# Moving four steps in TensorE's order of work in the first stage of a two-layer hybrid trunk kernel

### Which function is being tuned?

```python
mod = (silu(cond) @ mod_w[l] + mod_b[l])[:, None, :]
sh1, sc1, g1, sh2, sc2, g2 = split(mod, 6, axis=-1)
h = rms(x, norm_g[l, 0]) * (1 + sc1) + sh1
# layer 0: one projection, a gated linear recurrence (HGRN2) and attention (GQA) side by side
z = h @ w_in
qa, zf, zb, ia, ga, qb, kb, vb = split(z, ...)
...
chunk_state = einsum('bhnjk,bhnjv->bhnkv', kc * exp(b_last - b), vc)   # per chunk of 64 tokens
s_fin, s_prev = scan(lambda s, xs: (xs.dec * s + xs.upd, s), s0, ...)
o_inter = einsum('bhnik,bhnkv->bhniv', qc * exp(b), s_prev)
...
x = x + g1 * out
x = x + g2 * moe(rms(x, norm_g[l, 1]) * (1 + sc2) + sh2)               # 16 experts
# layer 1: a long convolution (Hyena) in place of recurrence and attention, then the same experts
```

### What does the change do?

In the list, the early half of the second projection is split: quarters 0 to 2 stay where they were, and the last quarter goes behind blocks 1 and 3 of `mod`. Block 8 changes places with the last chunk states. No instruction is added or removed.

```diff
-SCHED += [("early", 0), ("early", 1), ("R", 1), ("R", 3), ("rest", 1)]
+SCHED += [("early", 0, (0, 1, 2, 3)), ("early", 1, (0, 1, 2)), ("R", 1), ("R", 3), ("rest", 1), ("early", 1, (3,))]
 for _j in range(7):
     for _c in range(4):
         SCHED += [("proj", _j, _c)] + _GAPS.get((_j, _c), [])
         if _j >= 3 and _c < 2:
             SCHED += [("RS"[_c], _j + 1)]
-SCHED += [("U", 1, 1), ("R", 8), ("sc", 1), ("S", 8), ("R", 9), ("ex1",), ("S", 9), ("o",), ("oss", 0), ("sc", 0),
+SCHED += [("R", 8), ("U", 1, 1), ("sc", 1), ("S", 8), ("R", 9), ("ex1",), ("S", 9), ("o",), ("oss", 0), ("sc", 0),
...
-                    early_half(a[0], (0, 2, 1, 3))
+                    early_half(a[0], (0, 2, 1, 3), a[1])
```

### What did one profiled run look like?

One profiled execution on the slowest core, in us unless ns is written; L12 is line 12 of the kernel. 1 busy time (PEld: TensorE's weight loads), 2 busy tenths in 40 slices (PEclk: granted clock), 3 DMA queues, 4 the chain that ended last, 5 costly groups with the idle time before them and its releaser, 6 DMA issues.

```text
span 857.8 us, 13351 instructions
## 1 busy us (share of the span) xinstructions
PE 818.7 (95%) x5760; PEld 511.7 (60%) x5760; DVE 284.1 (33%) x587; ACT 176.4 (21%) x308; POOL 38.0 (4%) x67
## 2 busy tenths in 40 slices
PE   4999999899999999999999999999899999999997
PEld 3777777787643555345436888788654554455534
DVE  2155533513731212111113844581542121121213
ACT  4056013511411101111013111300411111110111
POOL 4100000020200000000000000000120000000000
PEclk8999999999999999999999999999899999999999
DMA  9999866685699999999999969457489999999991
GB/s 342 370 316 368 303 231 236 238 308 200 219 390 424 420 425 424 421 426 424 427 415 386 381 213 334 148 180 310 162 332 422 424 424 421 424 422 425 425 418 61
DMA packets 69221, 292.54 MB, mean 341 GB/s; under 512 B 4017, under 2 KB 6182, under 8 KB 48628
## 3 DMA queue, kind: packets, MB, share of 16 engines
q1 hardware_dynamic: 67156, 289.70, 85.6%
q10 hardware_dynamic: 1248, 1.08, 0.5%
q0 software_dynamic: 768, 1.04, 0.4%
HBM read 290.10 MB, written 1.70 MB: 340 GB/s over the span
## 4 chain that ended last, share of the span: by engine, by line
PE 86%; DVE 8%; DMA 4%; ACT 1%; issue 1%; SPq 0%; DVEq 0%
PE ps L1955 25%; PE ps L1983 12%; PE ps L2093 6%; PE ps L1931 6%; PE ps L1535 5%; PE ps L1998 4%; PE ps L1599 4%; PE ps L1721 3%; PE ps L1807 3%; PE ps L1593 3%; PE ps L1574 3%; DMA ring<-in_moe_w_up 3%; PE ps L2089 1%; DVE xT L1205 1%; DVE hs L1175 1%
## 5 line engine op out<-in xcount | busy, mean ns | idle before, releaser
L1955 PE MATMUL ps<-ring,arena 128*64 128x512 f32 x832 | 223.6, 593 | 3.4 <-DMA ring<-in_moe_w_up 1.8
L1955 PEld LDWEIGHTS ps<-ring,arena 128*64 128x64 f32 x832 | 72.3, 137 | 111.1 <-issue 107.9
L1983 PE MATMUL ps<-ring,arena 128*64 128x512 f32 x512 | 113.4, 595 | 1.1 <-ACT arena L856 1.1
L1983 PEld LDWEIGHTS ps<-ring,arena 128*64 128x64 f32 x512 | 36.2, 137 | 66.4 <-issue 63.1
L1326 DVE SCALAR_TENSOR_TENSOR arena<-ps,arena 128x256 f32<-128x256 f32 x32 | 20.0, 666 | 153.1 <-PE ps L1955 153.1
L2093 PE MATMUL ps<-hs,ring 128*128 128x256 f32 x320 | 70.3, 380 | 0.0
L2093 PEld LDWEIGHTS ps<-hs,ring 128*128 128x128 f32 x320 | 60.5, 190 | 9.3 <-issue 1.4
L1931 PE MATMUL ps<-arena 128*128 (+1 forms) x512 | 60.0, 275 | 0.0
L1931 PEld LDWEIGHTS ps<-arena 128*128 128x128 f32 x512 | 58.4, 192 | 0.4 <-issue 0.4
L1955 PE MATMUL ps<-hs,arena 128*64 128x512 f32 x128 | 56.3, 593 | 0.0
L1535 PE MATMUL ps<-ring,csil 128*32 128x128 f32 x1536 | 50.9, 290 | 4.1 <-DVE arena L967 4.1
(11 more groups left out here) (312 smaller groups left out, 873.7 us busy)
## 6 DMA issues: line engine op xcount, KB each, us to landing
ring<-in_moe_w_up SPq DMA_DIRECT2D x64, 1024.0 KB, 15.8
ring<-in_moe_w_down SPq DMA_DIRECT2D x64, 1024.0 KB, 13.1
ring<-in_mod_w SPq DMA_DIRECT2D x24, 2048.0 KB, 12.9
ring<-in_moe_w_gate SPq DMA_DIRECT2D x20, 2048.0 KB, 13.2
hs<-in_moe_w_gate SPq DMA_DIRECT2D x8, 2048.0 KB, 15.2
ring<-in_hy_in_w SPq DMA_DIRECT2D x6, 2048.0 KB, 14.3
ring<-in_ab_in_w SPq DMA_DIRECT2D x4, 2048.0 KB, 12.7
arena<-in_moe_w_gate SPq DMA_DIRECT2D x4, 2048.0 KB, 15.0
```

The costliest lines, as they stand in the source:

```text
L1955: ins = mm(bank(4 + w)[e * 64:e * 64 + 64, :], xg[:, k, e * 64:e * 64 + 64], weights[:, k, :], start=(k == 0), stop=(k == KD - 1))
L1983: ins = mm(bank(6 + half)[e * 64:e * 64 + 64, :], hidT[:, f, e * 64:e * 64 + 64], down_unit(n + 4 + e)[:, f, half * 512:half * 512 + 512], ...
```

### How fast was the old version?

| | |
|---|---|
| median of three runs | 861.23 us |
| the three runs | 857.7, 861.23, 861.66 us |
| the profiled execution (given by its span alone) | 857.8 us |
| mean granted TensorE clock in it | 0.988 |
| TensorE busy with matmuls | 818.7 us (95%) |
| VectorE busy | 284.1 us (33%) |
| ScalarE busy | 176.4 us (21%) |
| HBM traffic | 340 GB/s over the span, 424 in the long even stretches of the expert stages |

### What did the forecast say?

TensorE was taken to set the end where the change acts, pausing twice for VectorE; 1.7 + 2.8 = 4.5 us, less what other waits absorb, about 4 us, gave 857.2 us, range 853.5 to 860.8.

### Faster or slower?

The kernel now needs 0.62% less time.

The changed kernel took 854.71 us (median of six runs, 854.18 to 857.38) against 860.51 us for the kernel before in the same comparison: a ratio of 0.9938, 95% interval 0.9921 to 0.9956. So the change makes the kernel faster, by 5.3 us (3.8 to 6.8) in the first comparison and 4.2 us (2.8 to 5.6) in the second, as the ratios have it. Single executions of one kernel lie up to 6 us apart (856.74 to 862.77 us for the kernel before).

What follows compares the result with a forecast made beforehand.

Steps and rivals of the forecast that it cites:

- The first pause: TensorE's 1.71 us wait behind blocks 1 and 3: the moved quarter, 1.76 us, fills it almost exactly; gain 1.7 us.
- The second pause: TensorE's 1.46 us wait before the last chunk states: block 8 starts there at full clock, takes 1.96 us.
- It saves 2.5 to 3 us: Second pause: of 1.46 + 3.10 us, this much is saved by moving block 8, if the clock stays up.
- If the low clock only moves: Second pause: the low clock reappears elsewhere, and 1 to 1.5 us of the saving there are lost.
- The gain travels to the end: Scores, recurrence output, attention and weight stream follow: 4.5 us, less what other waits absorb, about 4 us.
- The strongest opposite case: Later low clock through scores and recurrence output (3.3 us), block 3's weights 2 us late: about 862.5 us; slower by over 0.5%: 0.05.

Runs made afterwards that it cites:

- second pair of traces: Both kernels run again unchanged, for a second trace of each: changed kernel 856.31 us against 860.79 us, ratio 0.9951.

### Why was the prediction right in its sum and wrong in one of its terms?

The main cause of the measured gain is that two pauses of TensorE, in which it waited for VectorE, were given products that needed nothing of that VectorE work. The first pause lay behind blocks 1 and 3 of `mod` (a block is a run of 64 matmuls on the conditioning vectors), the second ahead of the last chunk states of the recurrence. The first is worth 1.73 us: the stretch around it takes 33.45 us in all four traces that have its old order and 31.71 to 31.72 in all four that have the new one. The second is worth 1.69 us where traces at full clock are compared. Together they make 3.4 of the 5.3 us (3.8 to 6.8) and 4.2 us (2.8 to 5.6) that two comparisons measured.

The remaining 1.9 and 0.8 us are open. The second interval contains 3.4 us, the first doesn't. Part of the rest can be the granted clock of TensorE: of 44 timed executions of the kernel before, 12 had a mean clock of 0.987 or 0.988 and took 862.0 us on average, the other 32 took 859.6, and none of 16 executions of the changed kernel was below 0.990. As an estimate from these times, having none of them would be worth about 0.6 us (12/44 of 2.4). It isn't shown: the kernel before with its second pause filled with products of zeros had none below 0.991 in eleven executions and still took 860.13 us, against 860.01.

- *The first pause: 1.7 us by moving one quarter of an early half, products of a projection that need nothing of these blocks, behind blocks 1 and 3.* Right. The stretch from the first product of the first two projections to their end became 1.73 and 1.74 us shorter in two pairs of traces (each kernel was traced twice). The wait was gone, and the weights of the blocks had landed in time. With this change alone the kernel took 857.64 against 860.01 us, by the ratio of the runs 2.6 us less (1.3 to 3.8).
- *The second pause: block 8, moved into it, takes 1.96 us and runs past VectorE by about 0.4 us.* Right: 1.96 us, and 0.6 us past. With this change alone the kernel took 858.13 against 860.01 us, 2.4 us less (1.1 to 3.7).
- *It saves 2.5 to 3 us, of which 1.1 us because block 8 no longer runs at a low clock.* This is the term that was mis-sized; it went into the sum at 2.8 us, although its own figures give 2.6 (1.46 + 3.10 - 1.96). In the old order with the clock up, the stretch from the chunk states ahead of the pause to block 9 takes 8.07 us (traced with only the first pause closed); in the new order it takes 6.38 (traced in the changed kernel twice, and with only block 8 moved). The order itself is therefore worth 1.69 us: the 1.46 us of the pause, and about 0.2 us where the chunk states and the scores of attention now overlap. The other part, 1.63 us in the first pair of traces, is clock, and it was larger there than the 1.1 us counted, since the scores behind block 8 had also run below full clock (2.48 us in place of 2.00). One trace had been read as a property of the kernel: with only the first pause closed the same 1.46 us of waiting stood in the trace, and block 8 behind it took 1.95 us.
- *If the low clock only moves, 1 to 1.5 us is lost.* This reserve is what the second pair of traces shows, at 1.6 us. The old order lost 1.65 us behind the second pause, at a granted clock of 0.53; the new order kept that stretch at 1.00 and lost 1.63 us in block 13 and behind it, at 0.66. The changed kernel's lead over the kernel before was 5.10 us at block 13 and 3.47 us at the output projection. In the first trace of the changed kernel the fall came in the attention products and block 12, and cost 1.1 us net of a slack of 2.0 us in front of block 13, where TensorE waits for VectorE at full clock. In the trace of the old order with its pause filled with zeros the clock stayed up all the way from there to the output projection, and 1.6 us were lost at a fall in layer 1's expert stage instead.
- *The gain travels to the end, since the weight stream waits for free buffers.* Right. In the first pair the lead was 5.12 us at the output projection and 5.46 us at layer 1's first norm, with the whole expert stage of layer 0 between them, and the loads of expert weights were issued as much earlier (at 204.72 us in the kernel before, at 199.60 in the changed one). In the second pair the lead was 3.47 and 3.26 us, and these loads were issued 3.47 us earlier (203.79 and 200.32).
- *857.2 us, 4 us less than before.* Measured: 854.71 us (5.8 us less by the medians), then 856.31 us (4.5 us less). That 4 us lies so near both is partly luck: 1.1 us of it was a low clock of one execution, and the runs show 3.4 us for the two places, a clock part that differs from execution to execution, and a rest that is open.

The strongest opposite case, late weights for block 3 and a low clock over the recurrence's output, didn't come about: blocks 1 and 3 ran without a gap, and that output's products ran at a clock of 1.00.

On the clock the rows show this. It has two levels, 2.4 GHz at a granted clock of 1.00 and 1.2 GHz in the low stretches, whose mean of 0.53 to 0.66 mixes both. In the first stage the low stretches followed short waits in the part from 137 to 171 us, where the runs between waits are short; behind the first pause, with 17 us of unbroken products ahead of it and 14 us behind, no fall was seen in any of the four traces that have it. Which wait is followed by a fall differs between executions of one kernel. The Trainium skill, page "TensorE: Matmul & The Clock Gate", Part 1, says that the monitor behind the clock runs freely and isn't set anew when a kernel starts, so that the number of slow matmuls at its start varies from run to run. In the traces of the changed kernel the place of a fall varied too, inside the kernel: at 160 us in one execution and at 166 us in the other. What decides it here wasn't settled.

### What carries over to other kernels?

When TensorE waits for another engine to turn its last result into its next operand, look in its own list for products that need nothing of that turn, of about the wait's length, and put them in between: the gain is the wait, and it lasts to the end if nothing else bounds the stages behind. Don't add to it the slow instructions seen behind the wait in one trace before a second trace of the same kernel shows them, and be ready for them to turn up behind another wait when this one is closed, as in the second trace of the changed kernel. Two short changes in separate places can be run each alone, as here: 2.6 and 2.4 us, and 4.2 to 5.3 us together. With intervals of more than 1 us to either side, these times don't give the size of one pause; the length of the same stretch in several traces does, to a few hundredths.

### What did the runs show of the hardware?

A wait of 1.46 us was followed by half the clock in two of three executions, a wait of 1.71 us between two long runs of products in none of four. Five falls in the first stage, in four traces, cost 1.59 to 1.65 us each. A sixth lasted longer: it slowed TensorE's work by 3.1 us, of which a slack of 2.0 us took up all but 1.14. TensorE's start on the first early products differed by 1.72 us between traces (24.50 us in the first trace of the kernel before, 26.22 us with only block 8 moved), well ahead of the change.
